# Filter layers on both partition halves, modulation units regrouped, QKV row statistics two tiles ahead

## The edit

The filter layers use all 128 partitions: positions 0 to 511 on the lower half, 512 to 1023 on the upper. Biases, frequency, w2 and w3 are loaded into both halves (12 small transfers instead of 7), the sine argument is computed on 128 x 512 instead of 64 x 1024, and the matmuls of layers 2 and 3 alternate between the two row halves of TensorE. One modulation unit stands between layers 2 and 3 and three behind layer 3; the others follow two by two the first ten DFT tiles. The decay is loaded ahead of w_mod, the DFT matrices ahead of unit 3. In the QKV stage the square of tile i+2 stands behind the modulation of tile i on ScalarE, its variance behind the split of tile i on VectorE, and its root behind the head statistics of tile i-1. The diff, cut to its core:

```diff
+    xsq_early = at("xsq_early", [P, DM], 88)
...
-    fw2 = at("fw2", [ORD, ORD], 93.25)
-    fcol = at("fcol", [ORD, 3], 93.5)
-    fw3 = at("fw3", [ORD, 2 * HYW], 94)
-    farg = at("farg", [ORD, 2, 512], 98)
-    fk = at("fk", [ORD, 2, 512], 102)
-    fsin = at("fsin", [ORD, 2, 2, 512], 106)
-    fw3m = at("fw3m", [ORD, 2, HYW], 114)
+    fw2 = at("fw2", [P, ORD], 93.25)
+    fcol = at("fcol", [P, 3], 93.5)
+    fw3 = at("fw3", [P, 2 * HYW], 94)
+    farg = at("farg", [P, 512], 98)
+    fk = at("fk", [P, 512], 102)
+    fsin = at("fsin", [P, 2, 512], 106)
+    fw3m = at("fw3m", [P, 2, HYW], 114)
...
-    LAYER3 = [(1, 0), (0, 0)] + [(1, tt) for tt in range(1, TT)] + [(0, tt) for tt in range(1, TT)]
+    LAYER3 = [(side, tt + 4 * g) for side, tt in [(1, 0), (0, 0), (1, 1), (1, 2), (1, 3), (0, 1), (0, 2), (0, 3)]
+              for g in (0, 1)]
...
         sp.dma_start(sel[:, :], t["sel"]).then_inc(S["sel_in"], 16)
-        for n in range(3):
-            load_wmod(n)
         sp.dma_start(decay[:, :, :], t["decay"].rearrange("(t p) c -> p t c", p=P)).then_inc(S["decay_in"], 16)
         sp.dma_start(bias_r[:, :], t["hyena_bias"][0:1, :]).then_inc(S["bias_in"], 16)
+        for n in range(2):
+            load_wmod(n)
         sp.wait_ge(S["part_z"], 1)
         for b in range(COLB, MB):
             r, o = GROW + (b - COLB) // 2, order[b] * 512
             sp.dma_start(part[r:r + 1, b % 2, :], t["b_mod"][0:1, o:o + 512]).then_inc(S["brow_in"], 16)
+        load_wmod(2)
+        sp.dma_start(fwd[:, :, :], t["fwd"]).then_inc(S["fwd_in"], 16)
         for n in range(3, 6):
             load_wmod(n)
-        sp.dma_start(fwd[:, :, :], t["fwd"]).then_inc(S["fwd_in"], 16)
...
-        for h in (0, 1):
-            last = pe.matmul(bank[h][0:ORD, :], fw1[:, :], feat[:, h * 512:(h + 1) * 512], start=True, stop=True)
+        pe.wait_ge(S["filt_in"], 12 * 16)
+        for g in (0, 1):
+            last = pe.matmul(bank[0][g * ORD:(g + 1) * ORD, :], fw1[:, :], feat[:, g * 512:(g + 1) * 512],
+                             start=True, stop=True)
         last.then_inc(S["l1_ps"], 1)
...
+        keep_clock(10)
+        pe.wait_ge(S["sin_ok"], 1)
+        for g in (0, 1):
+            half = slice(g * ORD, (g + 1) * ORD)
+            last = pe.matmul(bank[2][half, :], fw2[half, :], fsin[half, 0, :], start=True, stop=True)
+        last.then_inc(S["l2_ps"], 1)
         mod_unit(pe, 0)
-        keep_clock(5)
-        mod_unit(pe, 1)
-        keep_clock(5)
-        mod_unit(pe, 2)
-        mod_sums(pe, 0)
-        keep_clock(4)
-        pe.wait_ge(S["sin_ok"], 1)
-        for h in (0, 1):
-            last = pe.matmul(bank[2 + h][0:ORD, :], fw2[:, :], fsin[:, 0, h, :], start=True, stop=True)
-        last.then_inc(S["l2_ps"], 1)
-        mod_unit(pe, 3)
-        keep_clock(5)
-        mod_unit(pe, 4)
-        mod_sums(pe, 1)
-        keep_clock(5)
-        mod_unit(pe, 5)
-        keep_clock(5)
+        keep_clock(12)
         pe.wait_ge(S["sin_ok"], 2)
         pe.wait_ge(S["w3_ok"], 1)
         for i, (side, tt) in enumerate(LAYER3):
+            half = slice(tt // 4 * ORD, (tt // 4 + 1) * ORD)
             if i >= 4:
                 pe.wait_ge(S["h_ok"], i - 3)
-            pe.matmul(bank[i % 4][:, :], fsin[:, 1, tt // 4, (tt % 4) * P:(tt % 4 + 1) * P], fw3m[:, side, :],
+            pe.matmul(bank[i % 4][:, :], fsin[half, 1, (tt % 4) * P:(tt % 4 + 1) * P], fw3m[half, side, :],
                       start=True, stop=True).then_inc(S["l3_ps"], 1)
-            if i in (6, 12):
-                mod_unit(pe, 6 + i // 12)
-                if i == 6:
-                    mod_sums(pe, 2)
-        for n in (8, 9):
+            if i >= 4 and i % 2 == 1:
+                keep_clock(3)
+        for n in (1, 2):
             mod_unit(pe, n)
-            keep_clock(4)
-            if n == 8:
-                mod_sums(pe, 3)
+            if n == 2:
+                mod_sums(pe, 0)
+            keep_clock(6)
+        mod_unit(pe, 3)
+        keep_clock(4)
...
-            for n in (2 * i + 10, 2 * i + 11):
+            for n in (2 * i + 4, 2 * i + 5):
...
-            for dst, src in ((feat[:, :], t["feat"]), (fw1[:, :], t["filt_w1"][0]), (fw2[:, :], t["filt_w2"][0]),
-                             (fcol[:, 0:1], one(t["filt_b1"][0])), (fcol[:, 1:2], one(t["filt_b2"][0])),
-                             (fcol[:, 2:3], one(t["filt_freq"][0])), (fw3[:, :], t["filt_w3"][0])):
+            for dst, src in ((feat[:, :], t["feat"]), (fw1[:, :], t["filt_w1"][0])):
                 act.dma_start(dst, src).then_inc(S["filt_in"], 16)
+            for g in (0, 1):
+                half = slice(g * ORD, (g + 1) * ORD)
+                for dst, src in ((fcol[half, 0:1], one(t["filt_b1"][0])), (fcol[half, 1:2], one(t["filt_b2"][0])),
+                                 (fcol[half, 2:3], one(t["filt_freq"][0])), (fw2[half, :], t["filt_w2"][0]),
+                                 (fw3[half, :], t["filt_w3"][0])):
+                    act.dma_start(dst, src).then_inc(S["filt_in"], 16)
...
-            if layer == 0:
-                rows_out(0)
             act.wait_ge(S["sin_in"], layer + 1)
-            act.activation(fsin[:, layer, :, :], farg[:, :, :], ACT.Sin).then_inc(S["sin_ok"], 1)
-            rows_out(layer + 1)
-        rows_out(3)
+            act.activation(fsin[:, layer, :], farg[:, :], ACT.Sin).then_inc(S["sin_ok"], 1)
         for side, h in ((1, hdif), (0, hsum)):
             act.wait_ge(S["h_ok"], LAYER3.index((side, TT - 1)) + 1)
             act.activation(habs[:, side, :, :], h[:, :, :], ACT.Abs).then_inc(S["habs_ok"], 1)
-        rows_out(4)
+            rows_out(1 - side)
...
-            act.activation(xsq[:, :], xt[:, par, :], ACT.Square, accum_out=stat[:, 0, par:par + 1]
+            act.activation((xsq_early if isinstance(i, int) and i < 2 else xsq)[:, :], xt[:, par, :], ACT.Square, accum_out=stat[:, 0, par:par + 1]
...
-            ahead = not (isinstance(i, int) and i == KT - 1)
-            if ahead:
-                tile_square(i + 1, h + par, 1 - par)
             act.wait_ge(S["xT_ps"], i + 1)
             need(act, "hs_ok", i)
             for k in range(DK):
                 last = act.activation(hfull[:, k, :], bank[6 + k // 4][:, (k % 4) * P:(k % 4 + 1) * P], ACT.Identity,
                                       bias=mod_t[:, k, w:w + 1], scale=scale1[:, k, w:w + 1])
             last.then_inc(S["full_ok"], 1)
-            if ahead and not (isinstance(i, int) and i == 0):
-                tile_root(i + 1, 1 - par)
+            if not (isinstance(i, int) and (i == 0 or i >= KT - 2)):
+                tile_square(i + 2, h + 1, par)
...
-            if 5 + i < MB:
-                rows_out(5 + i)
-            if COLB <= 4 + i < MB:
-                gate_out(4 + i)
+            if 2 + i < MB:
+                rows_out(2 + i)
+            if COLB <= 1 + i < MB:
+                gate_out(1 + i)
             if i == 9:
                 tile_square(0, 0, 0)
             if i == 10:
                 tile_root(0, 0)
+                tile_square(1, 0, 1)
+            if i == 11:
+                tile_root(1, 1)
             if i == 12:
                 modulate1(0, 0, 0)
-            if i == 13:
-                tile_root(1, 1)
...
+        tile_square(2, 1, 0)
+        tile_root(2, 0)
...
             act.activation(qst[:, 1, g], qst[:, 0, g], ACT.Sqrt).then_inc(S["qsd_ok"], 1)
+            if not (isinstance(i, int) and i >= KT - 3):
+                tile_root(i + 3, 1 - par)
...
-            for h in (0, 1):
-                v.tensor_scalar(farg[:, h, :], bank[b + h][0:ORD, :], fcol[:, layer:layer + 1], fcol[:, 2:3],
-                                ALU.add, ALU.mult)
+            v.tensor_scalar(farg[:, :], bank[b][:, :], fcol[:, layer:layer + 1], fcol[:, 2:3], ALU.add, ALU.mult)
             v.drain()
-            v.tensor_scalar(fk[:, :, :], farg[:, :, :], 1.0 / (2 * math.pi), MAGIC, ALU.mult, ALU.add)
+            v.tensor_scalar(fk[:, :], farg[:, :], 1.0 / (2 * math.pi), MAGIC, ALU.mult, ALU.add)
             v.drain()
-            v.tensor_scalar(fk[:, :, :], fk[:, :, :], -MAGIC, None, ALU.add)
+            v.tensor_scalar(fk[:, :], fk[:, :], -MAGIC, None, ALU.add)
...
+        variance(1, 1)
+        root(1, 1)
...
         def normalise(i, h, par):
 
-            ahead = not (isinstance(i, int) and i == KT - 1)
-            if ahead:
-                variance(i + 1, 1 - par)
             v.wait_ge(S["full_ok"], i + 2)
-            if ahead:
-                root(i + 1, 1 - par)
+            if not (isinstance(i, int) and i == KT - 1):
                 scale_rows(i + 1, h + par, 1 - par)
             v.wait_ge(S["kv_ps"], i + 1)
             v.wait_ge(S["hT_in"], i * 32 + 32)
@@ -1667,6 +1660,8 @@
             v.drain()
             v.tensor_tensor(hs_lo[:, par, :, :], hfull[:, :, :], hs_hi[:, par, :, :].bitcast(fp32), ALU.subtract
                             ).then_inc(S["hs_ok"], 1)
```

(33 more changed lines are left out.)

## The computation

```python
silu_c, silu_cc = silu(c), silu(c_ctx)
mod, mod_c = silu_c @ w_mod + b_mod, silu_cc @ w_mod + b_mod   # w_mod 1024 x 6144, 24 MB
# implicit filter, L = 1024 positions, 33 features, order 64
h = sin(freq * (z @ w1 + b1))            # w1 33 x 64
h = sin(freq * (h @ w2 + b2))            # w2 64 x 64
h = (h @ w3) * exp(-t * abs(deltas))     # w3 64 x 1024, then a 2048-point DFT of the filter
# input projection of 1024 latent and 256 context tokens
hx = rms_norm(x, g1) * (1 + sc1) + sh1
q, k, v = rms_norm(hx @ w_q), rms_norm(hx @ w_k), hx @ w_v     # and rotary on q, k
```

## Baseline

| | before |
|---|---|
| time, median of 3 | 2497.62 us |
| profiled execution: time, span | 2498.14 us, 2496.3 us |
| granted TensorE clock, mean over the span | 0.961 |
| busy TensorE / VectorE / ScalarE / GpSimd | 93% / 72% / 59% / 16% |
| first matmul of layer 3 (L876) | 33.78 us |
| first matmul of the DFT (L219) | 68.69 us |
| tenth DFT tile leaves PSUM (L1287, ScalarE) | 129.15 us |
| first QKV matmul (L301) | 157.48 us |
| last QKV tile leaves PSUM (L1321, ScalarE) | 267.38 us |

### One profiled run, no edit

One profiled execution on the slowest core, in us unless ns is written; L12 is line 12 of the kernel. 1 busy time (PEld: TensorE's weight loads), 2 busy tenths in 40 slices (PEclk: granted clock), 3 DMA queues, 4 the chain that ended last, 5 costly groups with the idle time before them and its releaser, 6 DMA issues.

```text
span 2496.3 us, 31014 instructions
## 1 busy us (share of the span) xinstructions
PE 2327.8 (93%) x10740; PEld 1811.3 (73%) x10740; DVE 1800.8 (72%) x1594; ACT 1462.0 (59%) x1549; POOL 389.8 (16%) x241
## 2 busy tenths in 40 slices
PE   8988899989998972999999999999999999999997
PEld 3357785456665862888887887888887888887886
DVE  3447544465554346898897897898897898897896
ACT  1244220156665332777776776776776776776774
POOL 0026200235553000010110110110110110110110
PEclk8998999989999985999999999999999999999999
DMA  7844203110001234999999999999999999999995
GB/s 278 279 164 122 72 25 131 44 36 1 1 0 51 101 145 180 370 370 375 382 374 364 378 372 366 377 370 372 378 369 366 377 370 369 379 373 362 378 372 173
DMA packets 312710, 647.00 MB, mean 259 GB/s; under 512 B 14632, under 2 KB 76588, under 8 KB 311954
## 3 DMA queue, kind: packets, MB, share of 16 engines
q1 hardware_dynamic: 305930, 622.85, 69.7%
q0 software_dynamic: 6176, 22.02, 3.1%
q10 hardware_dynamic: 488, 0.42, 0.1%
HBM read 615.88 MB, written 20.97 MB: 255 GB/s over the span
## 4 chain that ended last, share of the span: by engine, by line
issue 68%; PE 16%; POOL 8%; POOLq 4%; DMA 2%; DVE 1%; ACT 1%; ACTq 0%; DVEq 0%; SPq 0%
POOL prob L796 5%; PE psum L219 4%; PE psum L301 3%; PE psum L302 3%; PE psum L303 3%; POOLq L825 1%; POOL xg L810 1%; POOLq L827 1%; DMA wmod<-in_w_mod 1%; POOL out L828 1%; PE psum L230 1%; POOLq L772 1%; POOL rtmp L770 1%; PE psum L876 1%; POOLq L763 0%
## 5 line engine op out<-in xcount | busy, mean ns | idle before, releaser
L1942 DVE TENSOR_TENSOR lring<-wring,hring 128x2048 fp32r<-128x2048 f32 (+1 forms) x528 | 1164.6, 2254 | 172.0 <-ACT hring L1483 172.0
L1483 ACT ACTIVATE hring<-wring 128x2048 fp32r<-128x2048 f32 (+1 forms) x528 | 953.2, 1895 | 18.0 <-PE psum L303 13.5
L301 PE MATMUL psum<-hring,xe_hi 128*128 128x512 f32 (+1 forms) x1408 | 554.7, 394 | 19.9 <-DVE lring L1942 15.2
L303 PE MATMUL psum<-hring,xe_lo 128*128 128x512 f32 (+1 forms) x1408 | 545.3, 387 | 0.0
L302 PE MATMUL psum<-lring,xe_hi 128*128 128x512 f32 (+1 forms) x1408 | 544.3, 387 | 0.0
L301 PEld LDWEIGHTS psum<-hring,xe_hi 128*128 128x128 f32 x1408 | 266.6, 189 | 71.8 <-DVE lring L1942 18.1
L303 PEld LDWEIGHTS psum<-hring,xe_lo 128*128 128x128 f32 x1408 | 266.1, 189 | 52.2
L302 PEld LDWEIGHTS psum<-lring,xe_hi 128*128 128x128 f32 x1408 | 266.8, 189 | 48.8
L301 PE MATMUL psum<-hring,hidT_hi 128*128 128x512 f32 (+1 forms) x704 | 275.0, 391 | 1.4 <-DVE hidT_lo L1956 1.4
L302 PE MATMUL psum<-lring,hidT_hi 128*128 128x512 f32 (+1 forms) x704 | 274.4, 390 | 0.0
L303 PE MATMUL psum<-hring,hidT_lo 128*128 128x512 f32 (+1 forms) x704 | 274.3, 390 | 0.0
(11 more groups left out here) (286 smaller groups left out, 2891.0 us busy)
## 6 DMA issues: line engine op xcount, KB each, us to landing
wring<-in_w_gate SPq DMA_DIRECT2D x160, 1024.0 KB, 8.8
wring<-in_w_up SPq DMA_DIRECT2D x160, 1024.0 KB, 9.8
wring<-in_w_down SPq DMA_DIRECT2D x160, 1024.0 KB, 9.4
wmod<-in_w_mod SPq DMA_DIRECT2D x24, 1024.0 KB, 6.3
wring<-in_w_gate SPq DMA_DIRECT2D x32, 384.0 KB, 6.7
wring<-in_w_up SPq DMA_DIRECT2D x32, 384.0 KB, 8.1
wring<-in_w_down SPq DMA_DIRECT2D x16, 768.0 KB, 9.2
wh<-in_w_in SPq DMA_DIRECT2D x12, 512.0 KB, 4.4
```

The lines of the kernel that those rows point to most:

```text
L301: pe.matmul(ps, hi, w_hi, start=first, stop=False)
L303: return pe.matmul(ps, lo, w_hi, start=False, stop=last)
L1483: act.activation(hring[u % RH][0:r, 0:c], wring[u % RW][0:r, 0:c], ACT.Copy).then_inc(S["hi_ok"], counts(i, u))
L1942: v.tensor_tensor(lring[u % RW][0:r, 0:c], wring[u % RW][0:r, 0:c], hring[u % RH][0:r, 0:c].bitcast(fp32), ALU.subtract).then_inc(S["lo_ok ...
```

## A guess before measuring

It took VectorE to pace layer 3, loads at 341 GB/s to limit the DFT stretch, and VectorE's wait for ScalarE's root to hold QKV, with GpSimd and TensorE soon binding. Sum: 2497.6 - 12 - 12 = 2474 us, range 2460 to 2488.

## Timing with the edit

The edit saved 0.95% of the run time.

| | before | after |
|---|---|---|
| time, median of 5 | 2491.81 us (2487.28 to 2499.06) | 2467.76 us (2466.84 to 2471.35) |
| ratio of the times, 95% interval | | 0.9905 (0.9879 to 0.9931) |
| profiled execution: time, span | 2498.14, 2496.3 us | 2467.76, 2466.0 us |
| first matmul of layer 1 | 8.67 us | 15.50 us |
| first matmul of layer 3 | 33.78 us | 27.87 us |

The medians differ by 24.05 us; in the profiled executions, which the marks come from, the spans differ by 30.3 us. The median after is that of all five executions; one of them took 6001.86 us and is left out of the range and the ratio. The saving in the traces comes in three stages, read as differences of the marks: 8.4 us up to the first QKV matmul, 11.1 us in the QKV stage (120.0 to 109.0 us), and 10.4 us between the first and the last expert result (1393.0 to 1382.6 us), where the change has no line.

What follows compares the result with a forecast made beforehand.

Steps and rivals of the forecast that it cites:

- two terms of 12: The forecast's sum: QKV stage starting about 12 us earlier, plus 12 us saved inside the QKV stage.
- Layer 3 some 9 us earlier, after a delay of 3 us by the small transfers: Filter layers: packed argument halves VectorE's work, five more small transfers delay layer 1 about 3 us; layer 3 some 9 us earlier.
- The two row halves overlap, VectorE sets the pace near 14 us: Layer 3: row halves overlap as a unit's four column groups do, eight passes in 1.07 us; VectorE then bounds, near 14 us.
- The DFT 24 us earlier: Start of the DFT, after layer 3: claimed about 24 us earlier, at 45 us instead of 68.69 us.
- Half of the 24 us is lost again by the six moved units and their loads: DFT to QKV: moved units cost 9 us of TensorE, loads and stores need 65 to 75 us; QKV starts about 12 us earlier.
- 12 us in the QKV stage, 1.5 us per tile: QKV stage: root wait, square and root refinement leave the loop; 1.5 us counted for each of eight tiles, 12 us.
- Nothing after the QKV stage changes: Stages behind QKV, including the experts: the forecast's sum gave them no term, only the two 12 us savings ahead.

## Looking back

### Why the total was right and the parts were not

The forecast was 2474 us, in a range of 2460 to 2488; measured were 2467.76 us, 24.05 us below the kernel before, and faster, as was forecast. The forecast had also summed 24 us, as two terms of 12. That the two savings agree so closely is luck: the saving is made of other terms, one of which the forecast did not have.

**The main cause.** The two profiled executions differ by 30.3 us: 8.4 us up to the first QKV matmul, 11.1 us in the QKV stage, 10.4 us between the first and the last expert result. Three things make it.

(1) The QKV row statistics. With nothing else changed the QKV stage took 110.5 instead of 120.0 us and the first expert result came 11.9 us earlier.

(2) TensorE's clock ahead of the DFT. Before, TensorE paused 0.94 us for a modulation weight at 40.3 us and then ran at half clock until about 65 us (0.65 over 34 to 68 us). The kernel before with nothing but 76 idle instructions at its start (waits for something long done) didn't pause there, kept 1.00, and began the QKV stage 9.2 us earlier, at 148.26 us. The whole change kept 1.00 too and began it at 149.11 us. What stands between the two nearly cancels. With the filter layers packed and the units left where they were, the stage began at 142.36 us: 1.6 us of the 5.9 are there when the tenth DFT tile leaves PSUM (118.37 against 119.95 us; 118.96 us with the 76 instructions in the packed kernel too), so the packing is worth 1.0 to 1.6 us once the clock is up; the other 4.3 us come behind it, where the statistics make the hand-over shorter (with them alone the way from the tenth tile to the first QKV matmul went from 28.3 to 24.0 us). Moving the units out then cost 6.8 us. The packed kernels kept the clock without idle instructions; their layer 3 starts later as well (37.26 us with the units left in place, 33.78 us before), but whether that is the reason no run shows.

(3) The length of TensorE's code. The same 76 instructions took the stretch of the experts, which the change doesn't touch, from 1393.0 to 1383.8 us; the change, with 38 passes and 38 weight loads more, has 1382.6 us. This term is the least certain, as is said below.

The idle instructions alone, in whole kernels timed side by side, saved 17 us of 2497 (ratio 0.9926, 0.9905 to 0.9946). The medians before and after are 24.05 us apart, less than the profiled spans: the profiled execution of the kernel before (2498.14 us) was one of the slower ones.

- *Layer 3 some 9 us earlier, after a delay of 3 us by the small transfers.* Wrong size: it started 5.9 us earlier. The transfers (12 instead of 7) delayed layer 1 by 6.8 us, from 8.67 to 15.50 us (16.09 us with the order of the large loads as before, so it isn't that order); the packed argument did halve VectorE's operations (1.22 to 0.69 us, 0.69 to 0.43 us).
- *The two row halves overlap, VectorE sets the pace near 14 us.* The first half is right: a pair of tiles takes TensorE 1.13 us, against 0.93 us for one tile before. The second is not: from its start to the next unit layer 3 took 15.1 us, but TensorE set that pace, with three dummy matmuls behind each pair; without them it took 11.3 us, VectorE multiplied without a pause, and the DFT began 3.1 us earlier. The Trainium skill, in "TensorE: Matmul & The Clock Gate", Part 3, says that weight loads overlap matmuls in flight only when the row groups differ. The 1.13 us agree with an overlap; whether loads or passes overlap these rows don't tell.
- *The DFT 24 us earlier.* It was 17.75 us: the transfers took 4 us of the difference, and TensorE was still busy with unit 3 and dummies when VectorE had the input ready, at 48.4 us, 2.5 us before the DFT. The forecast read the clock of 0.65 in the rows, but gave it no term and put the gain down to the packed work. Of the 17.75 us, 9.3 us came without any packing once the clock stayed up.
- *Half of the 24 us is lost again by the six moved units and their loads.* Right: of the 17.75 us 9.4 us were lost, of which 2.6 us are waits for modulation weights; with the statistics left as before, which shorten the hand-over, it was 11.4 us. The QKV stage thus started 8.4 us earlier, not 12. With the units put back in the packed kernel it started 6.8 us earlier still, so the moving was a loss on its own.
- *12 us in the QKV stage, 1.5 us per tile.* Right: 11.1 us in the stage. The wait for the root (10.9 us) went altogether. In the window 200 to 240 us GpSimd is now busy 29.59 of 40 us, VectorE 32.62 and TensorE 35.47, up from 26.10, 28.72 and 33.91, at a clock of 0.91 instead of 0.83; TensorE still waits for VectorE's split, and which of the three holds a tile now no run separates.
- *Nothing after the QKV stage changes.* This unspoken step failed: 10.4 us came in the expert stretch. Without them the profiled executions would differ by some 20 us, and not by the 24 of the forecast.

How the place of the code costs time is only partly seen. Between the sixteen expert results lie 15 steps, most of them 92.1 us long. The time lost is in the few steps that take longer, 95 us or more, and each of these is a step in which the fetching of instructions sets in again or doubles against the step before (packets of instructions are counted from one result to the next):

| kernels | packets in all | longer steps, of 15 | packets in each of them | in the other steps |
|---|---|---|---|---|
| before; statistics alone; units put back; no dummies in layer 3 | 92 | 6 each | 6 | 3 or 4 |
| after; without the statistics; before with 76 idle instructions | 57 | 2 each | 3 | 0 to 4 |
| units put back, with 76 idle instructions | 48 | 1 | 3 | 0 to 4 |

In the kernel before the six longer steps (95.0 to 96.6 us) hold 23.3 us above 92.1 us each, in the kernel after the two (98.1 and 98.4 us) hold 12.3 us; that difference, 11.0 us, accounts for the 10.4 us (the other steps of the kernel after are a little longer). One of the longer steps of before, in windows of 2 us:

```profile
core 0: us, PE busy (x) PEld busy (x) DVE busy (x) ACT busy (x) POOL busy (x), PEclk, DMA share, GB/s
1350.00:1352.00 2.00, 1.96 (x9) 1.30 (x7) 2.00 (x3) 2.00 (x2) 0.00 (x0) 1.00 1.07 391
1352.00:1354.00 2.00, 0.00 (x0) 0.00 (x0) 2.00 (x2) 2.00 (x2) 0.00 (x0) 1.00 1.03 384
1354.00:1356.00 2.00, 1.59 (x6) 1.32 (x7) 2.00 (x2) 2.00 (x2) 0.00 (x0) 0.87 1.06 392
1356.00:1358.00 2.00, 2.00 (x7) 1.54 (x6) 2.00 (x1) 0.14 (x1) 0.00 (x0) 0.50 1.06 405
```

TensorE waits 2.5 us there, for VectorE's split of a weight tile, and then runs at half clock. The stretch is 1390 us or more in all four kernels with 92 packets and 1384 us or less in all four with 57 or 48, but no run shows which engine's fetch held up what, and none has the 76 instructions behind the loop, so the length of the whole program is not told apart from the place of the loop. Nor is the size firm, as each stretch is read from one execution. With the statistics alone (92 packets) ten executions had a median of 2478.85 us, with the rest of the change alone (57 packets) 2483.62 us. Their first expert results were 7.0 us apart; if these hold for the medians, the stretches differ by some 2 us (an estimate), and not by the 13.5 us of the two traces. The Trainium skill, in "Runtime: NRT & Kernel Launch", section "Instruction fetch mechanics", says that instructions are fetched in blocks of 16 KiB and that a taken branch whose target isn't in the window that is held has to wait for a fetch. The profile agrees with the size (1.51 MB in 92 packets, 16.4 KB each); the stall at the branch no row here shows.

### What to carry to other kernels

Read a gain stage by stage from marks in both traces before believing its reason: a total that comes out as forecast can hide a term that failed and one that nobody thought of. Where a stretch shows a low granted clock, look for the idle time just ahead of its fall, here 0.94 us of wait for one load, and price it; a start 3.9 us later that avoided the wait was worth 9.2 us here. And when a change alters the number of instructions ahead of a long loop, time the old kernel with as many idle instructions added: here that control alone saved 17 us, where the whole change saved 24. A control should differ in one thing only: these instructions moved both the start and the code, and only the marks told the two gains apart.

### What the hardware showed that was not expected

- An idle time of 0.94 us of TensorE (40.3 to 41.2 us, before) was followed by some 24 us at half clock (0.50 from 41.5 to 65 us), though TensorE was shown busy all through them; in the packed kernel with the units put back, 1.21 us idle at 42 us was followed by none. The length of one pause alone doesn't tell.
- With 76 instructions that do nothing put ahead of a loop that starts a millisecond later, that loop took 9.2 us less (1393.0 to 1383.8 us), and 12.8 us less in a second pair of kernels (1390.5 to 1377.7 us), in one profiled execution of each.
- The kernel before varies by 26 us between executions (2482.65 to 2508.59 us in 19), while four of the kernel after lie within 4.5 us. Four are few: the same kernel without the QKV statistics varies by 17.5 us in ten (2475.15 to 2492.64 us).
